# A two-layer mixer block with a conv/attention block behind it: late query tiles and the order around the first gate product

### Which function is being tuned?

```python
def _branches(h, w_in, ...):
    f_in, f_gate, g_u, g_v, g_gate, c_q, c_kv, k_rope, a_gate = _split_in(h @ w_in)
    ...
    q, k, v = _mla_qkv(c_q, c_kv, k_rope, ...)

def _mla_qkv(c_q, c_kv, ...):
    q = (_rmsnorm(c_q, q_a_g) @ w_uq).reshape(b, n, A_HEADS, A_QK)      # 256 -> 768 columns
    ...
    q = _rmsnorm(q, q_norm_g)
    k = _rmsnorm(k, k_norm_g)
    ...                                                                  # rope on 32 of each head's 96 columns

def first_block(...):
    for l in range(2):
        ...
        ox = _blocked_attention(qx, k_all, v_all) * jax.nn.silu(ax)      # ax: the attention gate, 512 columns
        x = x + gate * (jnp.concatenate([fx, gx, ox], -1) @ w_out[l])
```

### What does the change do?

`q_proj` can now be called for one of its two tiles. In layer 0 tile 2 is projected in step 3 and tile 3 in step 4, behind the first half of `agate` 2; both go to bank 6 and the one after it. The gate products that begin in steps 0, 2 and 4 are given the banks 4, 5 and 5. ScalarE copies tile 2 out in step 3 and tile 3 in step 4, ahead of the squares of both. On VectorE the product of `agate` 0 moves to the front of step 2, and the scaling of the late keys (`hscale`) moves from steps 2 and 3 to 3 and 4. The work itself stays the same.

```diff
@@ -394,9 +394,9 @@
                 e.matmul(o, wl[:, b], xh(k), start=False, stop=False, skip_group_check=True)
         W.given[c] = M.now()
 
-    def lin_first(key, wname, l, cols, n, xh, xl, N, xw):
-
-        free = ps.take(key, hold=True)
+    def lin_first(key, wname, l, cols, n, xh, xl, N, xw, at=None):
+
+        free = ps.take(key, hold=True, at=at)
         c, wh, wl = weights(key, (wname, l, tuple(range(KD)), cols), KD * P)
         o = ps.ap(key, N)
         pe.wait_ge(*free)
@@ -714,11 +714,14 @@
                         e.matmul(o, K.ckvl[:, x], wh[:, b], start=False, stop=True, skip_group_check=True).then_inc(*M.up((l, nm, t)))
             W.given[c] = M.now()
 
-        def q_proj(p):
-            got = [weights((l, "uq", p, m), ("w_uq", l, (m,), (0, 768)), 768) for m in range(2)]
-            for t in (2 * p, 2 * p + 1):
+        def q_weights(p):
+            return [weights((l, "uq", p, m), ("w_uq", l, (m,), (0, 768)), 768) for m in range(2)]
+
+        def q_proj(p, ys=(0, 1), got=None, at=None):
+            got = got or q_weights(p)
+            for t in (2 * p + y for y in ys):
                 x = slice(t * P - x0, (t + 1) * P - x0)
-                pe.wait_ge(A[l, "cq", 1], *ps.take((l, "q", t), 2))
+                pe.wait_ge(A[l, "cq", 1], *ps.take((l, "q", t), 2, at=at))
                 for cc, w in ((0, 512), (512, 256)):
                     o = ps.ap((l, "q", t), w, cc)
                     for m, (c, wh, wl) in enumerate(got):
@@ -728,7 +731,7 @@
                         pe.wait_ge(V[l, "cql", m])
                         i = e.matmul(o, g.cql[:, m, x], wh[:, cc:cc + w], start=False, stop=m == 1, skip_group_check=True)
                 i.then_inc(*M.up((l, "q", t)))
-            for c, _, _ in got:
+            for c, _, _ in got if 1 in ys else ():
                 W.given[c] = M.now()
 
         def heads_T(nm, p, x, y):
@@ -873,13 +876,16 @@
                 if nm == "gws":
                     spatial()
                 elif a == 0:
-                    half = lin_first((l, nm, m), "w_in", l, (OFF[nm] + P * m, P), 4, xh, xl, N, ht)
+                    half = lin_first((l, nm, m), "w_in", l, (OFF[nm] + P * m, P), 4, xh, xl, N, ht, (4, 5, 5)[i // 2] if l == 0 and i < 6 else None)
                 else:
                     lin_rest(half, xh, xl, N, ht, ht)
                     if (nm, m) == ("gu", 1):
                         M.mark(("hread", l))
             if l == 0 and i == 3:
-                q_proj(1)
+                late_q = q_weights(1)
+                q_proj(1, (0,), late_q, 6)
+            if l == 0 and i == 4:
+                q_proj(1, (1,), late_q, 6)
             if i in BEGUN[l]:
                 m = BEGUN[l][i]
                 begun.append(lin_first((l, "wout", m), "w_out", l, (P * m, P), 4, xh, xl, N, mt))
@@ -1241,8 +1247,8 @@
                 e.activation(g.X[x][:, y * 768:y * 768 + 512], ps.ap((l, "kn", t)), ACT.Copy, scale=g.stat[:, 4 + t:5 + t]).then_inc(*A.up((l, "kn", t)))
                 ps.give((l, "kn", t), A.now())
 
-        def q_take(p, x, *free):
-            for y in range(2):
+        def q_take(p, x, *free, ys=(0, 1)):
+            for y in ys:
                 t = 2 * p + y
                 ac.wait_ge(M[l, "q", t], V[l, "stat"], *free)
                 e.activation(g.X[x][:, y * 768:(y + 1) * 768], ps.ap((l, "q", t), 768), ACT.Copy, scale=g.stat[:, t:t + 1]).then_inc(*A.up((l, "q", t)))
@@ -1388,8 +1394,9 @@
             if l == 0 and i == 2:
                 highs((l, "uq", 1, 1), 0)
             if l == 0 and i == 3:
-                q_take(1, 1, M[l, "qT", 0, 1, "r"], K.pool[l, "dftg", 1])
+                q_take(1, 1, M[l, "qT", 0, 1, "r"], K.pool[l, "dftg", 1], ys=(0,))
             if l == 0 and i == 4:
+                q_take(1, 1, ys=(1,))
                 squares("q", 1, 1, 2, V[l, "ksum", 1])
             if 0 <= i - LATE[l] < 4:
                 mix_high(i - LATE[l])
@@ -2016,6 +2023,8 @@
                 norm(i)
             if soon(l, i):
                 beside(*BESIDE[l][i][:2])
+            if l == 0 and i == 2:
+                beside(*BESIDE[l][1][:2])
             if i - 1 in BESIDE[l] and not soon(l, i - 1) and BESIDE[l][i - 1][2] and BESIDE[l][i - 1][0] in ("gu", "gws"):
                 beside(*BESIDE[l][i - 1][:2])
             if l == 1:
@@ -2030,8 +2039,8 @@
                     hsum("k", 1, 0, 2, 2)
                 if i == 1:
                     rsqrt(*ss_of(2))
-                if i in (2, 3):
-                    hscale("k", 1, 0, 2, (i - 2,))
+                if i in (3, 4):
+                    hscale("k", 1, 0, 2, (i - 3,))
                 if i == 2:
                     lows((l, "uq", 1, 1), 0)
                 if i == 7:
@@ -2058,7 +2067,7 @@
             for t in tiles:
                 if i == min(out_step(l, t) + 1, ni + 3):
                     out(t)
-            if i - 1 in BESIDE[l] and not soon(l, i - 1) and BESIDE[l][i - 1][2] and BESIDE[l][i - 1][0] in ("agate", "ggate"):
+            if i - 1 in BESIDE[l] and not soon(l, i - 1) and BESIDE[l][i - 1][2] and BESIDE[l][i - 1][0] in ("agate", "ggate") and (l, i) != (0, 2):
                 beside(*BESIDE[l][i - 1][:2])
             if i in BEGUN[l]:
                 lows((l, "wout", BEGUN[l][i]), min(3, 4 - BEGUN[l][i]))
```

### What did one profiled run look like?

How to read it: one execution, slowest core, us unless ns; L and a number is a source line. 1 busy time by engine, 2 the same in 40 slices (tenths; PEclk the granted TensorE clock), 3 DMA queues, 4 the chain that set the end, 5 groups by cost and what they waited for, 6 DMA issues and landing times.

```text
span 865.4 us, 13620 instructions
## 1 busy us (share of the span) xinstructions
PE 838.7 (97%) x5464; PEld 701.7 (81%) x5464; DVE 622.5 (72%) x1235; ACT 447.3 (52%) x783; POOL 39.2 (5%) x43
## 2 busy tenths in 40 slices
PE   8999999999999998999999999999999999999996
PEld 4678667766786987779988888998999988888885
DVE  4545867867367788875699999968597766565565
ACT  3343655455443575664444444656553855555552
POOL 0000020000000004000002113000000000000000
PEclk9999999999999998999999999999999999999999
DMA  9785544202182233223665665541467365655541
GB/s 343 293 304 201 218 184 139 69 1 98 29 304 88 66 130 110 74 98 112 208 194 162 200 199 167 154 125 55 132 195 238 102 209 172 207 177 189 195 170 48
DMA packets 40862, 137.61 MB, mean 159 GB/s; under 512 B 4448, under 2 KB 4576, under 8 KB 40672
## 3 DMA queue, kind: packets, MB, share of 16 engines
q1 hardware_dynamic: 40224, 134.41, 47.2%
q10 hardware_dynamic: 576, 2.34, 0.7%
HBM read 135.69 MB, written 1.05 MB: 158 GB/s over the span
## 4 chain that ended last, share of the span: by engine, by line
PE 83%; DVE 10%; ACT 3%; DMA 2%; issue 1%; SPq 0%; POOLq 0%; DVEq 0%; POOL 0%
PE ps L434 9%; PE ps L1069 6%; PE ps L389 5%; PE ps L390 5%; PE ps L505 5%; PE ps L507 5%; PE ps L506 5%; PE ps L435 4%; PE ps L394 4%; PE ps L829 2%; DMA AF<-wmod 2%; PE ps L837 2%; PE ps L852 2%; PE ps L406 2%; PE ps L417 2%; DVE wlo L1597 2%
## 5 line engine op out<-in xcount | busy, mean ns | idle before, releaser
L1109 ACT ACTIVATE whi<-raw 128x1024 fp32r<-128x1024 f32 (+3 forms) x213 | 211.3, 1003 | 103.6 <-DMA raw<-wpack 64.7
L1597 DVE TENSOR_TENSOR wlo<-raw,whi 128x1024 fp32r<-128x1024 f32 (+3 forms) x213 | 241.2, 1156 | 26.1 <-ACT whi L1109 25.8
L389 PE MATMUL ps<-hx,whi 128*128 128x256 f32 (+1 forms) x384 | 116.0, 302 | 3.0 <-DVE wlo L1597 3.0
L434 PE MATMUL ps<-hx,whi 128*128 128x512 f32 x320 | 113.9, 398 | 0.0
L390 PE MATMUL ps<-hx,whi 128*128 128x256 f32 (+1 forms) x384 | 113.2, 295 | 0.0
L394 PE MATMUL ps<-hx,wlo 128*128 128x256 f32 (+1 forms) x332 | 97.9, 295 | 0.0
L435 PE MATMUL ps<-hx,wlo 128*128 128x256 f32 x320 | 89.8, 280 | 0.0
L389 PEld LDWEIGHTS ps<-hx,whi 128*128 128x128 f32 x384 | 74.7, 194 | 6.1 <-DVE wlo L1597 3.2
L390 PEld LDWEIGHTS ps<-hx,whi 128*128 128x128 f32 x384 | 74.7, 195 | 1.5 <-issue 0.2
L434 PEld LDWEIGHTS ps<-hx,whi 128*128 128x128 f32 x320 | 60.1, 188 | 14.6
L505 PE MATMUL ps<-whi,hx 128*128 128x512 f32 (+1 forms) x192 | 71.1, 370 | 0.9 <-DVE AF L1741 0.9
(11 more groups left out here) (338 smaller groups left out, 1661.4 us busy)
## 6 DMA issues: line engine op xcount, KB each, us to landing
raw<-wpack SPq DMA_DIRECT2D x181, 512.0 KB, 4.3
AF<-wmod SPq DMA_DIRECT2D x48, 512.0 KB, 6.6
raw<-wpack SPq DMA_DIRECT2D x24, 256.0 KB, 3.0
raw<-wpack SPq DMA_DIRECT2D x6, 384.0 KB, 3.6
XT<-xin SPq DMA_DIRECT2D x4, 512.0 KB, 5.9
raw<-wpack SPq DMA_DIRECT2D x4, 432.0 KB, 5.2
AF<-l2rows ACTq DMA_DIRECT2D x1, 1024.0 KB, 6.2
out<-AF SPq DMA_DIRECT2D x4, 256.0 KB, 2.0
```

The costliest lines, as they stand in the source:

```text
L389: e.matmul(o, wh[:, b], xh(k), start=j == 0, stop=False, skip_group_check=True)
L434: e.matmul(ps.ap(key, 512).rearrange("p (s n) -> p s n", s=2), wh[:, b], K.hx[:, :, k, 0:256], start=k == 0, stop=False, skip_group_check= ...
L1109: e.activation(W.hi(i), W.raw(i), ACT.Copy).then_inc(*HI.up(j))
L1597: e.tensor_tensor(W.lo(i), W.raw(i), W.hi(i), ALU.subtract).then_inc(*LO.up(j))
```

### How long did it take before?

| | before |
|---|---|
| time, median of 3 | 869.17 us (864.73 to 870.96) |
| the profiled execution's own time | 867.2 us |
| its span in the profile | 865.4 us |
| TensorE matmul busy | 838.7 us (97%) |
| TensorE weight load busy | 701.7 us (81%) |
| VectorE busy | 622.5 us (72%) |
| ScalarE busy | 447.3 us (52%) |
| TensorE's granted clock, mean | 0.994 of full speed |
| chain that ended last | PE 83%, DVE 10%, ACT 3%, DMA 2% |

### What did the forecast say?

TensorE was taken to bound the kernel, its matmuls busy 97% of the span. With 1.72 us of old waits gone and the bank 4 wait added, pair 1 starts 3.5 us later: 869.2 + 3.5, some 872.5 us, range 867.5 to 876.5.

### Did it help?

Change in run time: +0.78%.

| | before | after |
|---|---|---|
| time, median | 867.68 us (864.73 to 871.53, 11 runs) | 873.87 us (871.31 to 876.99, 11 runs) |
| ratio to before | 1 | 1.0078, 95% interval 1.0061 to 1.0096 |
| the profiled execution's own time | 867.2 us | 872.26 us |
| its span | 865.4 us | 870.5 us |
| TensorE matmul busy | 838.7 us (97%) | 837.6 us (96%) |

The change makes the kernel slower by 0.8%. The busy time of every engine is the same within 1.1 us, so the 5.1 us between the two spans are looked for in TensorE's waits and in its clock.

What follows compares the result with a forecast made beforehand.

Steps and rivals of the forecast that it cites:

- The direction and the range: Whole kernel: slower, at 872.5 us, range 867.5 to 876.5; chance of staying within 1% 0.93.
- The 3.5 us: Layer 0, step 5: pair 1's transposition starts at about 151.0 to 151.2 us instead of 147.57, 3.5 us later.
- under half a per cent: Whole kernel: the change in time in either direction, about as large as the spread of the three times before.
- The new wait for bank 4: Step 5, TensorE: pair 1 finds bank 4 least recently used and must wait for ScalarE's copy of pair 0.
- Its length: From tile 3's end, about 145.85 us, ScalarE works 5.17 us through the copy of pair 0 before pair 1 starts.
- the two high parts: Step 4, ScalarE: 1.97 us of work behind tile 3, needing the buffers of the two query weight chunks.
- At most 1.72 us back: Late queries, TensorE: the waits of 0.73 us before the first tile and 0.99 us before the second both go.
- I expect the shift to reach the end: Behind pair 1: nothing there is work TensorE could leave out, so the 3.5 us carry through to the kernel's end.

### Why was the prediction right, and where a term was missing?

The main cause, as measured: the transposed probabilities of the second pair (a pair is one token tile and head of the attention) were put in a PSUM bank that ScalarE still had to empty, and TensorE stood idle for 5.28 us; the clock, at half behind that idle time, cost 1.65 us more. Against that stand 2.1 us gained by the rest of the change. With three other banks and nothing else changed, the kernel took 864.91 us instead of 873.87 us.

- **The direction and the range were right**: 872.5 us forecast, 867.5 to 876.5 as the range, 873.87 us measured, and 0.8% slower is within 1%.
- **That 872.5 us came within 1.4 us of it is in part luck.** The 3.5 us were added to 869.2 us, the median of three executions; over eleven the kernel before has 867.68 us. From there the same step gives 871.2 us. The loss itself was forecast as 3.5 us and as "under half a per cent"; the medians differ by 6.2 us, 0.8%.
- **The new wait for bank 4 was right.** By the least-recently-used rule the second pair's transposition was to get the bank of the first pair's and wait for ScalarE's copy of it. The trace has exactly that wait. Other banks alone took it away (21.75 us from step 3 to step 8 instead of 27.93), and so did copying the first pair one step earlier (21.85 us).
- **Its length was right**: the ScalarE work between the end of the last late query tile and that copy was summed to 5.17 us; measured 5.28 us. Moving the two high parts behind the copy shortened it by 1.96 us, for the 1.97 us that the prediction had for them. They stood there, as forecast, because ScalarE, which came to them early, had to wait 3.29 us for the buffers of the query weights, which TensorE gives back only when the last query tile is done. The other 3.32 us of the wait remained without them, as ScalarE's copy of that query tile also stands ahead of the copy of the first pair.
- **"At most 1.72 us back" was a little small.** The two waits that went had 1.72 us of idle time. With the bank wait removed the stretch is 2.08 us shorter, not counting 0.65 us more that TensorE then waits for the late keys. The start of the second pair was forecast 3.5 us later and came 150.94 - 147.57 = 3.37 us later.
- **The missing term: the clock.** The step "or 3.5 us later ... so I expect the shift to reach the end" took the wait to be all of the loss. Behind it TensorE ran at 1.2 GHz for 3.5 us, and the next pair was 1.65 us later still: 3.37 + 1.65 = 5.02 us, of which 4.87 us are left at the end of the layer. With the wait filled by twenty matmuls whose result nobody reads the clock stayed full and 1.59 us came back.
- **That nothing downstream would absorb the shift was right for the layer**: from step 8 to its end both kernels take 110.47 us.
- **What stays open**: the medians differ by 6.2 us, the changed stretch gives 4.75 us. The executions of the changed kernel with the lowest mean granted clock (0.987) had spans of 874.3 to 875.2 us, the others, at 0.989 to 0.994, 869.5 to 874.1 us, so some of them probably lose more to the clock than the traced one. What the clock costs does vary in places that the change does not touch: from a wait of 2.97 us in layer 1 to the next one of 1.46 us the trace of before takes 64.75 us and that of after 63.66 us. Why the median moved by more than the stretch is not shown.

What each half of the change does by itself was not run. That the earlier gate product on VectorE took away the first of the two old waits (0.73 us; it ended when VectorE was done with that product's work) and the split of the tiles the second (0.99 us, for ScalarE's copy of the first tile) is read from what they waited for, not tested alone; the pinned banks came with both.

### What carries over to other kernels?

When buffers are handed out by a least-recently-used rule, pin some of them only after writing down who holds and who frees each one in the next two steps: here the pins sent the second pair to a bank whose release stood behind some 5.2 us of another engine's queue. Also follow what the change releases later, not only what it takes: a weight buffer kept for one step more held up the engine whose copy the bank waited for, which made 1.96 of the 5.28 us. Price an idle stretch of several microseconds on TensorE with what the clock costs behind it, here 1.65 us on top of 5.28, and compare a short stretch around the change before comparing whole spans: here whole traces also differed by microseconds where nothing had been changed.

### What was not expected of the hardware?

- After 5.28 us of idleness the half clock cost 1.65 us, and after 3.32 us of it about the same: from the second pair to the fourth both kernels took 7.6 us, where the kernel with full clock and the wait filled took 6.03 us. With the shorter wait the clock fell only 1.4 us after work had begun again; with the longer one it fell 1.9 us after the last matmul's end, while TensorE still stood idle. In both, some 3.5 us of work ran at half clock. The waits of 0.73 and 0.99 us showed no fall. So the clock has to be looked for behind a wait as well as in it.
- The same wait can cost different amounts. The wait of 2.97 us in layer 1 stands in all six traces, within 0.02 us. The half clock around it lasted 6.8 us in the trace of before, 3.4 us in three others (the change, the change with other banks, the change with the first pair copied earlier) and did not come at all in two (with the two high parts moved behind the copy, and with the wait filled); from the wait's end to the next wait of 1.46 us these took 64.75 us, 63.66 to 63.67 us and 62.19 to 62.36 us.
- The half clock also came without idle time. With the wait filled, it came at about 82.8 us, long ahead of the change, behind 24 matmuls of one column that ran without a pause:

```profile
80.05 1.84 PE L684 MATMUL ps<-cst,wk 128*128 128x1 f32 x16
81.75 1.03 PE L688 MATMUL ps<-cst,acc 128*128 128x1 f32 x8
```

```profile
79.00:82.80 3.80, 3.80 (x35) 3.80 (x34) 0.00 (x0) 1.06 (x1) 0.00 (x0) 1.00 0.91 363
82.80:86.00 3.20, 3.20 (x15) 3.20 (x16) 2.54 (x10) 0.00 (x0) 0.00 (x0) 0.52 0.03 9
```

Three of the six traces have such a stretch there, three do not. What decides it is not shown.
- Only the part of the half-clock time in which TensorE works counts: the clock was at half from about 147.6 to 154.4 us, but only the 3.5 us from 150.9 us on cost anything, about half of them. The Trainium skill, "TensorE: Matmul & The Clock Gate", Terms, prices such time at its length times the share of the clock that is missing. For the 3.5 us of work that gives an estimate of 1.75 us, which agrees with the measured 1.65 us; for the whole 6.8 us it would give 3.4 us, twice what was measured, and the measurement decides.
